# The recurrence's head steps in the stage m1: later turns, one sum ahead of the products, and TensorE's opening wait in three parts

### What does this kernel compute?

```python
def hgrn2_recurrence(q, f_raw, i, lb):
    f = lb + (1.0 - lb) * jax.nn.sigmoid(f_raw.astype(jnp.float32))
    key = 1.0 - f
    logf = jnp.log(f)
    ...
    bc = jnp.cumsum(chunks(logf, HG_EXPAND), axis=3)
    def step(state, xs):
        qt, kt, vt, bt = xs
        o_inter = jnp.einsum('bhck,bhkv->bhcv', qt * jnp.exp(bt), state)
        diff = bt[:, :, :, None, :] - bt[:, :, None, :, :]
        decay = jnp.where(causal, jnp.exp(jnp.where(causal, diff, 0.0)), 0.0)
        scores = jnp.einsum('bhtk,bhtsk,bhsk->bhts', qt, decay, kt)
        o = o_inter + jnp.einsum('bhts,bhsv->bhtv', scores, vt)
        ...
        return new_state, o
...
        y_a = sliding_window_attention(qa, ka, va, attn_sinks[l]) @ w_attn_proj[l]
        o_h = hgrn2_recurrence(q_h, f_h, i_h, lb_table[l])
        o_h = rmsnorm(o_h, hg_norm[l]).reshape(B, S, HG_V_WIDTH).astype(x.dtype)
        y_h = (o_h * jax.nn.sigmoid(g_h)) @ w_hgrn_proj[l]
        merged = jax.nn.sigmoid(gate_a) * y_a + jax.nn.sigmoid(gate_h) * y_h
```

### Which lines change?

In m1, from its second iteration on, `head_begin`, `head_decay` and `head_products` stand on turns 4, 6 and 7, where they stood on 2, 4 and 5. In the first iteration they stay where they were, but the sum of turn 9 stands ahead of the products there. In gh the turns are unchanged. On ScalarE the exponential stands behind the copies of turn 6 in the text. On TensorE the opening of a head (m1 and gh) waited once, for all the products (`pr`); now it waits for ScalarE's copies (`cp`) ahead of the transposes, for the first two products (`rk`) ahead of the level products, and for `pr` ahead of the last product alone.

```diff
+        def head_turns(name, i):
+
+            return (4, 6, 7) if name == "m1" and not is_first(i) else (2, 4, 5)
...
# ScalarE
-            def head_side(h, p, begins, ends):
+            def head_side(h, p, begins, ends, turns_):
...
-                if p == 4 and not ends:
-                    head_decay(h + 1)
                 if p == 6:
                     act.wait_ge(SH["o"], h + 1)
                     nc.scalar.activation(o_sb[:, :], pss[:, 0, 0:S], ACT.Copy)
                     nc.scalar.activation(o_sq[:, :], pss[:, 0, 0:S], ACT.Square).then_inc(SH["sq"], 1)
+                if p == turns_[1] and not ends:
+                    head_decay(h + 1)
...
# VectorE, job()
+                        early = j.name == "m1" and is_first(i) and p == 9
+                        if early:
+                            take_sum(j, i, j.ends[p], dest(i, j.ends[p]))
                         if side:
                             side(i, p, final)
...
                         elif p in j.ends:
                             g = j.ends[p]
-                            take_sum(j, i, g, dest(i, g))
+                            if not early:
+                                take_sum(j, i, g, dest(i, g))
...
# VectorE, head_side()
-                if p == 2 and not ends:
+                if p == turns_[0] and not ends:
                     head_begin(h + 1)
                 if p == 3 and not begins:
                     head_low(h - 1)
-                if p == 5 and not ends:
+                if p == turns_[2] and not ends:
                     head_products(h + 1)
...
# TensorE, head_side()
                 if p == 0:
-                    pe.wait_ge(SH["pr"], h + 1)
+                    pe.wait_ge(SH["cp"], h + 1)
                     for a in range(2):
                         nc.tensor.transpose(pss[:, 2, a * P:(a + 1) * P], hg_v[:, a * P:(a + 1) * P], C_("ident"))
+                    pe.wait_ge(SH["rk"], h + 1)
                     for n in range(7):
...
+                    pe.wait_ge(SH["pr"], h + 1)
                     mm(pss[:, 2, S + P:2 * S], r_c[:, :], p_c[:, :]).then_inc(SH["s"], 1)
```

More of the change, by code:

```diff
@@ L920, in side @@
                         act.preload_act_table_set("natural_log_exp_and_others")
-                    head_side(i, head_turn(i, p), is_first(i), False)
+                    head_side(i, head_turn(i, p), is_first(i), False, head_turns("m1", i))
                     if p in (4, 10):
@@ L934, in side @@
                 def side(i, p, final):
-                    head_side(i + 4, p, False, final)
+                    head_side(i + 4, p, False, final, head_turns("gh", i))
                     if p == 0 and not is_first(i):
@@ L1541, in _ @@
                 job(J["gh"], lambda i, g: proj[:, ds(4 * i + 2 * g + DT, 2), :], None,
-                    lambda i, p, final: head_side(i + 4, p, False, final))
+                    lambda i, p, final: head_side(i + 4, p, False, final, head_turns("gh", i)))
                 head_full(HGH - 1)
```

### What does the profiler show before the change?

The page is one execution under the profiler, slowest core; times in us unless marked ns, Lnnn a source line. Parts: engine busy times, 40 slices in busy tenths (PEclk is TensorE's granted clock), DMA queues, the critical chain, the costliest instruction groups (busy, mean ns, idle before and its releaser), DMA issues.

```text
span 2616.5 us, 41917 instructions
## 1 busy us (share of the span) xinstructions
PE 2534.7 (97%) x14936; PEld 2224.3 (85%) x14936; DVE 1833.0 (70%) x2266; ACT 1306.2 (50%) x1701; POOL 28.1 (1%) x32
## 2 busy tenths in 40 slices
PE   4899998999999999999999999999999999999999
PEld 4888887888787888888888877888888888888888
DVE  6789998778788555677555566566677774477774
ACT  1345556666445444444444445455555554455543
POOL 0000000000000000000000000030000000000000
PEclk8699999999999999999999999999999999999999
DMA  9899984555594666798666655644655556555565
GB/s 373 301 337 305 315 298 153 166 159 153 186 315 142 193 187 189 233 308 271 191 188 190 193 170 176 185 147 150 188 177 187 187 189 206 186 184 191 189 194 165
DMA packets 493559, 550.69 MB, mean 210 GB/s; under 512 B 18856, under 2 KB 450992, under 8 KB 493456
## 3 DMA queue, kind: packets, MB, share of 16 engines
q1 hardware_dynamic: 492032, 544.20, 64.2%
q0 software_dynamic: 1424, 5.13, 0.7%
HBM read 547.14 MB, written 2.11 MB: 210 GB/s over the span
## 4 chain that ended last, share of the span: by engine, by line
PE 79%; DVE 11%; issue 5%; ACT 3%; DMA 1%; SPq 1%; DVEq 0%; ACTq 0%
PE psg L1888 75%; PE pss L1888 4%; DVE w_lo L1212 2%; ACT w_hi L671 2%; DVE gate_acc_mix L1199 1%; DVE first_acc L1283 1%; SPq L541 1%; DMA stage<-in_w_ada 1%; DVE proj L1171 0%; DMA raw<-in_w_in 0%; DVE Pq L1420 0%; DVE decay L1409 0%; DVE decay L1408 0%; DVE decay L1422 0%; DVE masked L1434 0%
## 5 line engine op out<-in xcount | busy, mean ns | idle before, releaser
L1888 PE MATMUL psg<-X,w_hi 128*128 128x512 f32 x4512 | 1579.0, 394 | 15.7 <-DVE proj L1171 11.4
L1212 DVE TENSOR_TENSOR w_lo<-raw,w_hi 128x1024 fp32r<-128x1024 f32 x832 | 1008.4, 1229 | 603.8 <-ACT w_hi L671 594.5
L671 ACT ACTIVATE w_hi<-raw 128x1024 fp32r<-128x1024 f32 x832 | 867.7, 1057 | 802.8 <-PE psg L1888 750.5
L1888 PE MATMUL psg<-X,w_lo 128*128 128x256 f32 x4512 | 1250.1, 282 | 0.0
L1888 PEld LDWEIGHTS psg<-X,w_hi 128*128 128x128 f32 x4512 | 842.7, 189 | 193.4 <-issue 18.2
L1888 PEld LDWEIGHTS psg<-X,w_lo 128*128 128x128 f32 x4512 | 855.1, 190 | 12.5 <-issue 1.4
L1888 PE MATMUL psg<-hid,w_hi 128*128 128x512 f32 x1664 | 575.8, 392 | 0.2 <-issue 0.2
L1888 PE MATMUL psg<-hid,w_lo 128*128 128x256 f32 x1664 | 458.5, 280 | 0.0
L1888 PEld LDWEIGHTS psg<-hid,w_hi 128*128 128x128 f32 x1664 | 309.8, 188 | 66.3 <-issue 0.6
L1888 PEld LDWEIGHTS psg<-hid,w_lo 128*128 128x128 f32 x1664 | 312.6, 188 | 3.3
L665 ACT ACTIVATE half<-psg 128x512 f32<-128x512 f32 x204 | 118.5, 581 | 3.3 <-PE psg L1888 3.3
(11 more groups left out here) (304 smaller groups left out, 1517.4 us busy)
## 6 DMA issues: line engine op xcount, KB each, us to landing
raw<-in_w_in SPq DMA_DIRECT2D x212, 512.0 KB, 4.4
raw<-in_w_ffn_in SPq DMA_DIRECT2D x176, 512.0 KB, 3.9
raw<-in_w_up SPq DMA_DIRECT2D x176, 512.0 KB, 4.8
raw<-in_w_ffn_out SPq DMA_DIRECT2D x88, 512.0 KB, 4.2
raw<-in_w_down SPq DMA_DIRECT2D x88, 512.0 KB, 3.5
gate_w_mix<-in_w_ada SPq DMA_DIRECT2D x160, 256.0 KB, 5.2
stage<-in_w_ada SPq DMA_DIRECT2D x64, 512.0 KB, 9.7
raw<-in_w_out SPq DMA_DIRECT2D x64, 512.0 KB, 4.4
```

Source lines behind the costliest of these rows:

```text
L671: nc.scalar.activation(w_hi[:, half_slot(j, p), :, :], raw[:, slot_of(j, p), :, :], ACT.Copy).then_inc(hi_ready, 1)
L1212: nc.vector.tensor_tensor(w_lo[:, hs, :, :], raw[:, slot_of(j, p), :, :], w_hi[:, hs, :, :].bitcast(F32), ALU.subtract).then_inc(raw_used, 1)
L1888: return nc.tensor.matmul(out_, l, r_, start=start, stop=stop)
```

### How long did it take before?

| what | us |
|---|---|
| median of three runs | 2619.07 |
| the profiled execution | 2618.38 |
| its span in the profile | 2616.5 |
| TensorE busy in the span | 2534.7 (97%) |
| VectorE busy | 1833.0 (70%) |
| ScalarE busy | 1306.2 (50%) |
| chain that ended last, share of TensorE's stage products (`psg`) | 75% of the span |
| stage m1 with its head steps | about 395 to 557 |
| stage gh | about 557 to 666 |
| from one m1 iteration to the next (TensorE opens a head at 474.35 and 513.34) | 38.99 |
| one turn of TensorE in m1, without waits (ScalarE's `w_hi` released at 482.75, 485.53) | 2.78 |

### Faster or slower?

Change in run time: -0.50%.

The changed kernel takes 2605.86 us (median of 6 runs, 2604.15 to 2608.39), the kernel before 2618.45 us (6 runs, 2617.42 to 2620.85). The ratio is 0.9950 with a 95% interval of 0.9939 to 0.9960, so the gain is 10.5 to 16.0 us, 12.6 by the medians. The profiled execution after took 2604.68 us, with a span of 2602.6 us.

A forecast was written before the change was run, and what follows sets the result against it. TensorE was taken to set the pace where the change acts, stopping only where VectorE is late. Terms 4.2 + 3.6 + 2.8 = 10.6 us, so 2619.1 - 10.6 = 2608.5 us, range 2606 to 2613.

The forecast's parts named there:

- all three places: Sum of turn 3 in m1, 4.2 us; sum of turn 9 in the first iteration, 3.6; split opening wait, 2.8.
- Three waits of 1.4 us: m1, sum of turn 3 behind the 3.8 us begin: with the begin on turn 4, 4.2 us go.
- weight loads have turns in reserve: TensorE's weight loads: said to have turns in reserve; no cost was counted for them.
- The wait of 3.9 us: First m1 iteration, sum of turn 9 behind 4.7 us of products: it now precedes them, counted 3.6 us.
- The 0.3 us taken off: Next head's products only just in time for TensorE, which has moved up: 3.6 counted for the 3.9 us wait.
- The wait at a head's opening in three parts: Four waits for the last copy of the products, 2.9 us together, nearly all go: counted 2.8 us.
- The slack of 0.9 us at the sum of turn 9: Three iterations, products ahead of that sum: ready about 0.9 us before TensorE needs its banks, no new wait.
- the strongest way to a slower kernel: Products and begin before turn 9's sum, past the slack: 7.6 us in three iterations, 22.8, ending 2631; slower 0.02.

### Why the prediction missed its range

The gain was forecast as 10.6 us, to 2608.5 us, with 2606 us as the low end; the kernel took 2605.86 us and gained 12.6 us. The direction and all three places were right. What failed was the sizing of the waits: each was priced at the idle time that the profile lists. Two terms came out too small, by 1.2 and 2.0 us, and one too large, so part of the error cancelled. Of the 2.6 us between forecast and measured time 0.6 us lie in the time before, 2619.07 us as the median of three executions and 2618.45 us of six; the rest is the gain.

**Main cause of the gain.** In stage m1 TensorE no longer stops four times for a sum of VectorE that stood behind 3.8 to 4.7 us of the recurrence's work: the begin (the next head's cumulative sums and differences, 3.8 us) three times, and the products (its operands for TensorE, 4.7 us) once. By the trace, from the first head's opening to the end of the stage gh, the kernel is 12.92 us shorter (260.11 to 247.19 us): 11.00 us of that in m1 and 1.92 us in the stage gh behind it. With each part made alone, the later turns gave 5.41 us in the three m1 iterations, the early sum 5.11 us in the first, and the split wait 1.91 us in gh, 12.43 us together; the other 0.48 us come where the early sum and the split wait meet, at the second head, whose opening waited 0.32 us with the early sum alone. By whole times the three parts gave 4.5, 4.2 and 1.8 us, 10.6 us for 12.6 us together, each known only to about 2.5 us; the division among them rests on one trace of each.

**Three waits of 1.4 us, counted as 4.2 us: mis-sized, 5.41 us.** Two of the iterations fell by 1.89 us each (38.99 to 37.10), where 1.44 us were listed, and the third by 1.63 us, where 1.32 us were listed. Of the other 0.45 us, 0.23 us are the overlap of two products that a wait breaks up, because the listed idle time begins only at the modelled end of the last one; and about 0.2 us are a second wait in the same iteration, for the weight remainder of turn 10 (`w_lo`, which VectorE makes). The premise that weight loads have turns in reserve was therefore wrong for the kernel before: with the products on turn 5, VectorE was so late that the weight load at 504.90 us had waited 0.27 us. The third iteration had the first of these two parts alone.

**The wait of 3.9 us, counted as 3.6 us: mis-sized, 5.1 us alone and 5.6 us with all parts in place.** Start to start, the stop itself cost 4.33 us (4.57 us before, 0.24 us after, from TensorE's `o_sq` product, which sums the squares of a head's output, to its next product). The turn behind it then took 4.17 us instead of 2.97 us, because the granted clock had fallen to 0.50, the lower of TensorE's two levels (1.2 of 2.4 GHz), and stayed there until 434 us: another 1.20 us. The prediction had no term for the clock. With small products placed in the wait, and the wait otherwise kept, the clock stayed at 1.00 in one execution and that turn took 2.87 us. (The Trainium skill, "TensorE: Matmul & The Clock Gate", section "What's actually happening", says that a monitor sets the array's clock by how busy it has been lately; by that rule, filling the wait would keep the clock up, and the trace agrees.) The price in clock is not fixed: behind the same 3.87 us it was 2.3 us in another execution (a turn of 5.28 us), and behind a wait of 3.19 us it was nothing. So how much of the 12.6 us of the medians is clock stays open, and that this trace shows 5.6 us here is in part luck. The 0.3 us taken off for products that are only just in time were right for the early sum alone (0.32 us listed), and the split wait took them away.

**The wait at a head's opening in three parts, counted as 2.8 us: too high, 1.9 us in gh and about 0.3 us at the first head.** The three openings that waited in gh became 1.05, 0.90 and 0.91 us shorter, start to start (4.36 to 3.31 us for the first). But the stretch from a head's opening to its `o_sq` product became longer by 0.53 and 0.38 us in the two heads that follow; the listed waits for `o_sq` (ScalarE's squares of the head's output) there grew from 0.68 us to 1.05 and 1.06 us. ScalarE's exponential stands ahead of them and waits for VectorE's begin, which did not move up with TensorE: in the first of the two heads it started 16.68 us behind the opening before (579.98 to 596.66) and 17.21 us after (566.54 to 583.75), 0.53 us more, so the wait moved on and took 0.91 us back. At the very first head the split wait alone opened 0.73 us sooner (6.57 us for 7.30 us from the last gate product) and gave 0.46 us of that back on the way to the `o_sq` product.

**The slack of 0.9 us at the sum of turn 9: right.** The sum of turn 9 was to be ready 0.9 us before TensorE needs its banks. In the third m1 iteration of the kernel after it ends at 498.73 us and TensorE opens the next group at 499.79 us, 1.1 us later, without a wait. This was the condition of the strongest way to a slower kernel, in which begin and products would both fall in front of that sum; the products did move there, the begin did not.

**The rest of the difference between the two traces.** The two profiled spans differ by 13.9 us, 1.0 us more than the stretch explains. The kernel after was already 2.24 us earlier at its last gate product ahead of the first head (394.25 for 396.49 us), where the code is the same. Of these, 1.58 us are clock: behind a wait of 2.40 us for the attention's weights (`probs`) the granted clock fell in the kernel before (a mean of 0.83 in 210 to 220 us) and stayed at 1.00 in the kernel after, and the way from there to the next gate product took 10.05 us (211.04 to 221.09) and 8.47 us (210.29 to 218.76). The kernel after then lost 0.84 us up to the first head, where its own clock was low (0.83 in 395 to 405 us, for 1.00 before).

**What stays open.** The other 0.66 us ahead of 187 us, and the 0.4 us that the kernel after was slower behind gh.

### What carries over to other kernels?

A stop of the engine that sets the pace costs more than its listed idle time: take the distance from start to start, against the same pair of instructions where it doesn't wait, and look at the granted clock of the turn behind it, which cost 1.2 us here. In an in-order engine put the step that another engine waits for ahead of the long work that nobody waits for yet, and before moving that work, count which sum it will then stand in front of. When a wait in a chain of two engines is shortened, look for the next wait in the same cycle: here, in gh, it gave back about a third (0.91 of 2.86 us).

### What did the runs show of the hardware that was not expected?

TensorE's clock fell to half in more places than behind the wait of 3.9 us, and only in some executions of what is the same code. One is ahead of the first head, behind a wait of 0.94 us and the eight products of two columns that follow it, the last gate product (1.05 us). Two windows of the kernel after (in single microseconds from 396 to 400 us the clock is 0.59, 0.50, 0.50 and 0.70):

```profile
396.00:398.00 2.00, 2.00 (x8) 1.76 (x8) 1.88 (x3) 1.97 (x3) 0.00 (x0) 0.55 0.21 54
398.00:400.00 2.00, 2.00 (x9) 1.67 (x8) 1.97 (x2) 1.99 (x3) 0.00 (x0) 0.60 0.81 253
```

In the trace of the kernel before the clock is 1.00 in these 4 us. The stretch from that gate product to the first head's opening took 8.14 us after, 7.30 us before with a wait of 0.56 us in it, and 6.57 us with the split wait alone at full clock. Three of the six traces have the dip at this place (the kernel after, the kernel with the later turns alone, the one with the early sum alone) and three have not. The other place is behind the wait of 2.40 us for `probs`, where four of the six have it (all but the kernel after and the one with the later turns alone); in the trace of the kernel before the clock was still 1.00 in 211 to 212 us, when TensorE ran again, and then 0.57, 0.50, 0.50 and 0.73. So part of the scatter of the whole times comes from the clock: about 1.6 us at the first place (8.14 less 6.57) and 1.58 us at the second. The times go the same way: of 25 executions of the kernel before, the twelve with a mean granted clock of 0.987 took 2615.07 to 2618.47 us, and twelve of the thirteen with 0.986 took 2619.10 to 2621.02 us (the other 2617.60). A comparison of single traces has to look at the clock of the stretch before it credits a difference to the code.
